# Three pooling projections split at half of their inner dimension and laid between the modulation products

**Profiler page.** How to read it: one execution, slowest core, us unless ns; L and a number is a source line. 1 busy time by engine, 2 the same in 40 slices (tenths; PEclk the granted TensorE clock), 3 DMA queues, 4 the chain that set the end, 5 groups by cost and what they waited for, 6 DMA issues and landing times. The chain is left out here.

```text
span 2131.5 us, 42402 instructions
## 1 busy us (share of the span) xinstructions
PE 1972.2 (93%) x17831; PEld 1050.9 (49%) x17831; DVE 939.1 (44%) x1811; ACT 378.8 (18%) x628; POOL 295.5 (14%) x387
## 2 busy tenths in 40 slices
PE   6999978998899999999898986999989999999998
PEld 4545543443243443434243433546576568884443
DVE  3933353332233333323232335385465465546564
ACT  3410331111111111111111113423133210000000
POOL 1000002221222222222122221002220000000000
PEclk9999988999999999999899998999997999999999
DMA  9523868999999999999999998500101402224451
GB/s 364 210 81 134 302 235 346 407 412 424 424 424 424 424 424 424 425 425 424 425 421 424 419 422 311 177 0 1 54 13 41 168 25 94 79 79 168 158 185 52
DMA packets 123718, 557.01 MB, mean 261 GB/s; under 512 B 16114, under 2 KB 19287, under 8 KB 74323
## 3 DMA queue, kind: packets, MB, share of 16 engines
q1 hardware_dynamic: 114032, 536.21, 62.6%
q0 software_dynamic: 8256, 16.83, 2.1%
q10 hardware_dynamic: 1282, 1.75, 0.2%
HBM read 542.53 MB, written 16.92 MB: 262 GB/s over the span
## 5 line engine op out<-in xcount | busy, mean ns | idle before, releaser
L1441 PE MATMUL ps<-W,x_modulated 128*32 128x512 f32 x2640 | 322.7, 613 | 38.9 <-DMA W<-in_w_gu 28.2
L1573 DVE TENSOR_SCALAR gate<-ps 128x256 f32<-128x256 f32 x77 | 32.7, 425 | 535.9 <-PE ps L1445 535.9
L1441 PEld LDWEIGHTS ps<-W,x_modulated 128*32 128x32 f32 x2640 | 91.5, 111 | 222.7 <-issue 159.0
L1441 PE MATMUL ps<-W_high,x_modulated 128*32 128x512 f32 x1376 | 172.8, 609 | 14.0 <-DMA W_high<-in_w_gu 11.5
L1533 ACT ACTIVATE sig<-gate 128x256 f32<-128x256 f32 x81 | 33.8, 417 | 828.6 <-DVE gate L1573 790.1
L1457 PE MATMUL ps<-W,hidden_turned 128*32 128x256 f32 x2736 | 164.2, 383 | 0.0
L2010 PE MATMUL ps<-turned_rows,W 128*128 128x512 f32 (+1 forms) x336 | 139.7, 574 | 1.7 <-PEq L132 1.4
L1457 PEld LDWEIGHTS ps<-W,hidden_turned 128*32 128x32 f32 x2736 | 101.7, 112 | 62.3 <-issue 19.7
L3059 PE MATMUL ps<-turned_rows,W 128*128 128x256 f32 x512 | 116.4, 380 | 2.3 <-PE ps L3059 2.1
L1371 POOL DMA_INDIRECT x_rows<-moe_xn,rows_idx x81 | 108.1, 1334 | 69.1 <-POOL rows_idx L1377 64.0
L3216 PE MATMUL ps<-W,mix_room 128*128 128x512 f32 x256 | 115.2, 593 | 1.7 <-PEq L2365 1.5
(11 more groups left out here) (608 smaller groups left out, 2778.3 us busy)
## 6 DMA issues: line engine op xcount, KB each, us to landing
W<-in_w_gu SPq DMA_DIRECT2D x139, 1024.0 KB
W<-in_w_down SPq DMA_DIRECT2D x71, 1024.0 KB
W_high<-in_w_gu SPq DMA_DIRECT2D x69, 1024.0 KB
W_high<-in_w_down SPq DMA_DIRECT2D x35, 1024.0 KB
W<-in_mlp_w SPq DMA_DIRECT2D x32, 1024.0 KB, 6.5
W<-in_w_ada SPq DMA_DIRECT2D x12, 2048.0 KB, 9.0
turned_rows<-in_w_gu SPq DMA_DIRECT2D x24, 1024.0 KB
h<-in_w_gu SPq DMA_DIRECT2D x24, 1024.0 KB
```

The costliest lines, as they stand in the source:

```text
L1441: last = pe.matmul(gu_out(j), xs[:, kk, :], quarter(ex.view(n), j), start=kk == 0, stop=False)
L1573: dve.tensor_scalar(gate[:], gu_bank[:, 0:256], SWIGLU_LIMIT, None, ALU.min).then_inc(gated, 1)
```

**Starting point.**

| | us |
|---|---|
| measured, median of 3 | 2137.21 (2132.17 to 2140.23) |
| span of the profiled execution | 2131.5 |
| TensorE busy in it | 1972.2 (93%) |
| VectorE busy in it | 939.1 (44%) |
| ScalarE busy in it | 378.8 (18%) |
| share of the DMA engines in the first 53 us | 9 tenths |

**Task.**

```python
mod = silu(c) @ w_ada + b_ada               # also for c_ctx; 1024 -> 6*1024
sh1, sc1, g1, sh2, sc2, g2 = split(mod, 6)
p = modulate(rmsnorm(x, norm_mix_w), sh1, sc1) @ w_in     # x: 512 rows, ctx: 256 rows
q, k, v, g, r_f, r_b, pool = split(p, ...)  # pool: 512 columns, x only
gk = log_sigmoid(r @ w_gk + b_gk) / 16      # then a chunked gated linear attention
mix = concat(gla_output(...), pool_project(pool_grid(pool), w_pool, pool_scale))
h = x + g1 * (mix @ w_out)
h = h + g2 * moe(modulate(rmsnorm(h), sh2, sc2))    # 32 experts, 4 per token
```

**Modification.** The first halves (slices 0 to 3) of `project(0)`, `project(1)` and `project(2)` now stand between `ada(2)`, `ada(3)` and their transposes; the second halves stand where the whole projections stood. `project(2)` gets a PSUM bank of its own (bank 2), and `spread(4)`, which uses that bank too, waits for its eviction. All six `turn_x` stand before `ada(2)`. On VectorE all six `scale` and what they need come ahead of `row(0)`; `evict_pool(3)` comes ahead of `windows(2)`. Two of the four pieces of the pooling weight are loaded ahead of `w_ada` pieces 2 and 3, the other two right behind them, and `w_r` last. ScalarE issues the eight small `w_gk` loads after its copies to `hT`.

```diff
+        job_bank = lambda j: ps[2] if j == 2 else ps[j % 2]
...
-            for t in range(4):
-                load(t, w_ada(t))
...
+            load(0, w_ada(0))
+            load(1, w_ada(1))
+            load_pool(0)
+            load_pool(1)
+            load(2, w_ada(2))
+            load(3, w_ada(3))
+            load_pool(2)
+            load_pool(3)
             sp.dma_start(w_r, w_cols(a["w_in"], *W_IN["r"])).then_inc(r_in, 16)
-            for p in range(4):
-                sp.dma_start(w_pool_in[:, 2 * p:2 * p + 2, :], ...).then_inc(pool_in[p], 16)
...
                 bank = spread_bank(t)
+                if t == 4:
+                    pe.wait_ge(ev_v, 3)
...
-                    if 2 <= j < 6:
+                    if 3 <= j < 6:
                         pe.wait_ge(ev_v, j - 1)
...
             ada(0)
+            turn_x(0)
+            turn_x(1)
+            pe.wait_ge(v_cols, 2)
             spread(0)
-            pe.wait_ge(v_cols, 2)
-            turn_x(0)
+            turn_x(2)
             ada(1)
-            turn_x(1)
+            turn_x(3)
             spread(1)
-            turn_x(2)
-            turn_x(3)
+            turn_x(4)
+            turn_x(5)
+            project(0, 0, 4)
             ada(2)
-            turn_x(4)
+            project(1, 0, 4)
             spread(2)
-            turn_x(5)
             ada(3)
+            project(2, 0, 4)
             spread(3)
 
-            project(0)
+            project(0, 4, KD)
             pe.wait_ge(r_in, 16)
...
             last.then_inc(r_mm, 1)
-            project(1)
+            project(1, 4, KD)
...
             gates(0)
-            project(2)
+            project(2, 4, KD)
...
-            row(0)
             dve.wait_ge(sq, NT)
...
-            scale(0)
-            scale(1)
+            for i in range(NT):
+                scale(i)
+            row(0)
             col(0)
             row(1)
-            scale(2)
-            scale(3)
             col(1)
-            scale(4)
+            modulate(0)
             row(2)
-            scale(5)
             col(2)
-            modulate(0)
             row(3)
             col(3)
             modulate(1)
...
             row(4)
+            evict_pool(3)
             windows(2)
-            evict_pool(3)
             col(4)
```

More of the change, by code:

```diff
@@ L301, in _, with load_pool @@
                 sp.dma_start(xt[i], src).then_inc(x_in[i], 16)
-            for t in range(4):
-                load(t, w_ada(t))
+            def load_pool(p):
+                sp.dma_start(w_pool_in[:, 2 * p:2 * p + 2, :], w_cols(a["w_in"], *W_IN["pool"])[:, 2 * p:2 * p + 2, :]).then_inc(pool_in[p], 16)
+            load(0, w_ada(0))
[6 more added lines that the diff above has]
+            load_pool(3)
             sp.dma_start(w_r, w_cols(a["w_in"], *W_IN["r"])).then_inc(r_in, 16)
-            for p in range(4):
-                sp.dma_start(w_pool_in[:, 2 * p:2 * p + 2, :], w_cols(a["w_in"], *W_IN["pool"])[:, 2 * p:2 * p + 2, :]).then_inc(pool_in[p], 16)
             for q in range(4):
@@ L396, in _ @@
                 act.wait_ge(sq, i + 1)
[L397 to L400, removed]
             act.wait_ge(msd, 1)
@@ L406, in _ @@
                     act.activation(hT[:, 4 * h:4 * h + 4, tile(i)], ps[2 * (i % 2) + h][:].rearrange("p (q t) -> p q t", q=4), ACT.Copy).then_inc(x_out, 1)
+            act.wait_ge(gk_zero, 1)
+            for q in range(4):
+                act.dma_start(wgk[32 * q:32 * q + 16, 0, :], a["w_gk_f"][0]).then_inc(gk_in, 16)
+                act.dma_start(wgk[32 * q + 16:32 * q + 32, 1, :], a["w_gk_b"][0]).then_inc(gk_in, 16)
             act.dma_start(masks[:], a["const_gla_masks"]).then_inc(const_in, 16)
@@ L589, in project @@
                             pe.wait_ge(pool_in[kk // 2], 16)
-                    last = pe.matmul(ps[j % 2][:, 0:n], lhs(kk), rhs(kk), start=kk == 0, stop=kk == KD - 1)
+                    last = pe.matmul(job_bank(j)[:, 0:n], lhs(kk), rhs(kk), start=kk == 0, stop=kk == KD - 1)
                 if hi == KD:
@@ L895, in evict_pool @@
                 dve.wait_ge(pj, j + 1)
-                dve.tensor_copy(poolT[:, j, :], ps[j % 2][:]).then_inc(ev_v, 1)
+                dve.tensor_copy(poolT[:, j, :], job_bank(j)[:]).then_inc(ev_v, 1)
             boxed = linker(dve, pch)
```

**Effect.** About level: a run takes 0.26% more time than it did.

| | before | after |
|---|---|---|
| median of 20 | 2134.28 us (2128.10 to 2140.23) | 2138.40 us (2132.47 to 2142.31) |
| ratio, 95% interval | | 1.0026 (1.0018 to 1.0033) |
| span of the profiled execution | 2131.5 us | 2139.5 us |
| TensorE busy in it | 1972.2 us (93%) | 1976.7 us (92%) |
| VectorE busy in it | 939.1 us (44%) | 939.3 us (44%) |

The kernel is slower by 0.26%, 5.5 us of 2134, within half a per cent. That sum started from the 2137.21 us of the first three executions; the median of all twenty is 2134.28 us. The added time is the better comparison: 5.1 us predicted, 5.5 us measured by the ratio and 4.1 us by the two medians.

The account below looks back on a forecast made before the run. TensorE was taken to set the pace up to the w_r product, VectorE from rT to row(7), then TensorE again. Delay 7.0 - 4.7 + 2.8 = 5.1 us, on 2137.21 us, gave about 2142 us; range 2135 to 2150.

Parts of the forecast that it names:

- That sum: Whole kernel: rT and row(7) 5.1 us later, giving about 2142 us; within half a per cent was given 0.85.
- VectorE, not TensorE, sets the time of row(7) and of the transpose behind it: From the copy of rT to row(7): VectorE works with no idle above 0.3 us, and spread(7) needs that row.
- The half products cost 7.0 us ahead of the w_r product: TensorE ahead of the w_r product: halves of project(1) and project(2) add 7.0 us, a whole projection taking 7.04.
- 4.7 us of TensorE's idle time are filled, two gaps of 1.5 and 1.3 us open: TensorE, ada(0) to project(0): nearly all 4.7 us idle filled; gaps open before the first modulated slice and modulate(1)'s first slice.
- Moving the eviction of project(3) ahead changes nothing in VectorE's sum: VectorE at windows(2): putting evict_pool(3) ahead of it changes nothing in VectorE's sum.
- What the transpose behind row(7) loses, all that follows loses: After spread(7), where VectorE waits 19.05 us for TensorE: TensorE leads again, so all that follows loses what spread(7) loses.
- The late rows 4 and 5 might stop TensorE and double the delay: At row(4), row(5): TensorE stops, exponentials and evictions slip, delay passes 10 us, about 2149; slower by over 0.5% given 0.11.
- On the faster side: TensorE leads, and 1.9 us are won: Rival at spread(7): TensorE sets its time, only its idle counts, 4.7 - 2.8 = 1.9 us won, 2135; no separate chance.

**Why the prediction was right.**

The main cause of the measured 0.26%: two half products that VectorE doesn't need soon were put ahead of the w_r product that it does need, so the copy of rT went from 48.07 to 54.04 us. VectorE has no slack from there to row(7), and row(7), the first state update behind it and the first gather for the experts all came 6.0 us later. The runs make a table of two edits, with the ratio to the kernel before, and from one profiled execution each the time from the start of ada(0) to the copy of rT and from there to row(7) (30.6 + 70.4 us in the kernel before):

| | eviction of project(3) ahead of windows(2) | behind it, as before |
|---|---|---|
| half products ahead of the w_r product | 1.0026 (1.0018 to 1.0033), the change; 36.9 + 70.4 us | 1.0020 (1.0008 to 1.0031); 37.0 + 70.4 us |
| whole products behind it | 1.0022 (1.0010 to 1.0034); 30.2 + 73.7 us | 0.9994 (0.9983 to 1.0005); 32.1 + 70.4 us |

With the eviction in its old place, the half products alone make the difference between 0.9994 and 1.0020, 0.26% or 5.5 us; these two kernels were measured against the same runs of the kernel before. In the traces the half products lengthen the first stretch, the eviction only the second, and only where rT is early. (Of the 32.1 us, 1.7 are a slower second half of project(0) in that execution.) The stop at the eviction, 3.15 us, is 0.15% of the time, and the two ratios of the lower row lie 0.28% apart: the times show that there is a second cost, its size is read from the trace.

Point by point:

- *VectorE, not TensorE, sets the time of row(7) and of the transpose behind it.* Right. In the kernel before, needless memsets on VectorE alone, with TensorE's list untouched, took the time up by 0.28% (0.14 to 0.42%). In the trace of the kernel before, TensorE waits 2.74 us for row(7).
- *The half products cost 7.0 us ahead of the w_r product.* Right: from start to start of the next instruction each took 3.54 us, 7.1 in all.
- *4.7 us of TensorE's idle time are filled, two gaps of 1.5 and 1.3 us open.* Nearly: the gaps were 1.78 and 1.36 us. 7.1 - 4.7 + 3.1 makes 5.5, rT moved by 5.97. The sum, predicted at 5.1 us, was a little small. The 0.5 us left over may be the first sixteen transposes, which took 2.94 us in that execution and 1.97 in that of another kernel with the same list of TensorE up to there; that isn't shown, and 0.97 us is more than is missing.
- *Moving the eviction of project(3) ahead changes nothing in VectorE's sum.* Right for the change as a whole, wrong as a rule. VectorE's work is the same, but an eviction waits for its product: with rT early, at 49.24 us, VectorE stopped 3.15 us at it, and undoing the half products alone left the kernel at 1.0022. The late rT hid this wait.
- *What the transpose behind row(7) loses, all that follows loses.* Right: the first state update and the first gather for the experts both came 6.01 us later, and the medians differ by 4.1 us, the ratio by 5.5.
- *The late rows 4 and 5 might stop TensorE and double the delay.* They did stop it, 3.81 and 1.30 us where it had waited nothing and 0.25, and the sixteen instructions behind the first wait took 9.42 us instead of 7.03. Still nothing doubled: TensorE was ahead of VectorE there, and at row(7) it waited 2.74 us, before and after.
- *On the faster side: TensorE leads, and 1.9 us are won.* It fell with the memsets.

TensorE idled less where the change acts, 3.1 us against 4.7 between ada(0) and the w_r product, and the kernel got slower. The Trainium skill, Perfetto Trace Analysis, section Optimization Strategies, says that in general the matmul engine should be kept as busy as possible, and that the engines that block the critical path are the ones to work on when it waits. The second half of that agrees with this trace, where TensorE waits 2.74 us for VectorE's row(7); the first half, taken by itself, misleads here: TensorE's idle time was filled with products that no engine needs soon, ahead of one that VectorE needs, and that cost 5.5 us.

Open: with one half product moved back and the other left ahead, row(7) started 4.07 us late but the time was at 1.0001 (0.9989 to 1.0014). In its profile 1.7 us of that were won back behind row(7), where eight matmul instructions ran 3.60 us instead of 5.30; whether the timed executions did the same isn't shown. Another 1.7 us of the 4.07 came from a slower second half of project(0) in that execution, 5.40 us instead of 3.70. With the copy of rT moved behind the first box sums, row(7) started 2.16 us earlier than in the changed kernel, but the time, 1.0023 (1.0012 to 1.0034), doesn't show a gain. The eviction was not moved alone in the kernel before.

**What to carry to other kernels.**

Before filling a gap of TensorE, look at which of its next products another engine without slack waits for, and keep that one first: filler belongs behind it. When a part is undone alone and nothing comes back, look in the trace for a second cost that the first had hidden, and undo both; two edits in a table of four cells tell more than two runs by themselves. An eviction moved up costs nothing only if its product is done when the engine gets there.

**What the runs showed of the hardware.**

TensorE's clock after a wait differs between executions of about the same stretch. After 2.74 us of waiting for row(7) the next eight matmul instructions of 128x512 took 5.30 us in the kernel before, and 3.61 after 2.75 us in the kernel with the memsets. The stretches behind the wait (TensorE's busy time, then its granted clock, DMA share and GB/s), the kernel before and then the one with the memsets:

```profile
118.90:123.00 4.10, 4.10 (x7) 0.60 1.06 397
```

```profile
126.00:129.50 3.50, 3.50 (x9) 1.00 1.05 397
```

The mean granted clock was 0.60 in the one and 1.00 in the other. The Trainium skill, TensorE: Matmul & The Clock Gate, section What's actually happening, gives two states, 1.2 and 2.4 GHz; a mean of 0.60 fits a stretch that is mostly at the lower one. In the kernel with the half products and the eviction moved back, a wait of only 1.37 us was followed by the same slowing, 5.40 us for eight instructions that took 3.70 in the changed kernel after 1.36 us (granted clock 0.68 and 1.00). Such a slowing is worth 1.7 us here, a third of what the change cost.

The first 2 MB piece of w_ada was ready between 17.07 and 19.06 us in the eight profiled executions, by the start of ada(0) that waits for it. Traces of single executions should therefore be compared by intervals from such an event, not by absolute times alone.
